# Launch by other queues and engines, and moved steps in the recurrence and the last projection of a transformer kernel

## The edit

At launch, ScalarE's queue loads the vector of gains (GpSimd's did), ScalarE runs a one-column copy before it waits for them, ScalarE makes the high part of the second weight tile, and TensorE takes two slabs of the first tile before the second tile (`lead=2`). In the recurrence, the copy that makes a head's first right-hand side is made right after the values' product, a few slots earlier. Two low parts ahead of cross attention's output projection, and three of the last projection, stand in other slots. The last projection's groups follow a list of steps instead of a line; the sums, root, spread, reload and output of half 0 stand three slots later. The last tile of half 1 is squared by ScalarE straight from PSUM into `N[:, 1, half(1)]`, VectorE copies it to `yt`, and its squares are not added by VectorE: TensorE sums both parts.

```diff
--- before.py
+++ after.py
@@ -362,7 +362,7 @@
 
         XO_EARLY = 2 * 2 * (KT - 2)
         XO_HIGH = [(XA_HEADS - 1, 21), (XA_HEADS - 1, 23), (XA_HEADS - 1, 25), (XA_HEADS - 1, 27), (XA_HEADS, 0), (XA_HEADS, 1)]
-        XO_LOW = XO_HIGH[0:4] + [(XA_HEADS, 5), (XA_HEADS, 6)]
+        XO_LOW = XO_HIGH[0:4] + [(XA_HEADS, 2), (XA_HEADS, 3)]
         XO_STEPS = ((0, 2), (1, 2), (11, 9), (14, 11), (17, 12), (27, 19), (30, 20), (31, XO_EARLY))
         N_GROUPS = 2 * KT * (KT - 1)
 
@@ -374,7 +374,7 @@
         SQ_FIN, SQ_FOX, SQ_FP = KT * NFIN, KT * NFOX, KT * (NFP + 1)
         ACC = {0: H[:, 2, :], 1: H[:, 3, :]}
 
-        FO_FROM, FO_TO = 4, 67
+        FO_STEPS = ((0, 4), (26, 49), (50, 91), (67, len(FO_GROUPS)))
         GO_FROM, GO_TO = 1, 62
 
         RET_LAG = {1: 10}
@@ -423,7 +423,10 @@
 
         def fo_groups(s):
 
-            return len(FO_GROUPS) * min(max(s - FO_FROM, 0), FO_TO - FO_FROM) // (FO_TO - FO_FROM)
+            for (a, first), (b, last) in zip(FO_STEPS, FO_STEPS[1:]):
+                if a <= s <= b:
+                    return first + (last - first) * (s - a) // (b - a)
+            return 0
 
         FO_MM, FO_ADDED = PART + KT - 1, PART
 
@@ -444,6 +447,8 @@
             return slice(c * HALF, (c + 1) * HALF)
 
         def half_squares(c, f):
+            if (c, f) == (1, KT - 1):
+                return N[:, 1, half(1)]
             return gp[f % 2][:, half(1 - c)] if c or f < KT - 2 else N[:, f % 2, half(c)]
 
         def parts_done(order, lo, hi):
@@ -563,7 +568,6 @@
         def _(pool):
             nc.gpsimd.memset(unit_col[:, :], 1.0).then_inc(eps_set, 1)
             nc.gpsimd.memset(eps[:, :], EPS).then_inc(eps_set, 1)
-            pool.dma_start(vec[:, :], vecs).then_inc(vec_loaded, 16)
             unit = unit_col[:, 0:1].rearrange("p (a b) -> p a b", a=1).broadcast_to([P, KT, P])
 
             def hi_slot(t, s, turn, d):
@@ -583,7 +587,9 @@
 
             pool.wait_ge(eps_set, 2)
             split_slot(0, 0, 1)
-            split_slot(1, 1, 1)
+            pool.wait_ge(w_hi_done, 2)
+            nc.gpsimd.tensor_tensor(wlo[1][:, :, :], raw[1][:, :, :], whi[1][:, :, :].bitcast(F32),
+                                    ALU.subtract).then_inc(w_split, 1)
             pool.dma_start(H[:, 3, :].bitcast(I32), positions.broadcast_to([P, S])).then_inc(pos_loaded, 16)
             for dst, src in ((const[:, :], consts), (row[:, :], rows.broadcast_to([P, N_SMALL])),
                              (small_raw[:, :, :], small_w), (poolw[:, :, :], pool_w)):
@@ -722,10 +728,11 @@
                         if among is not None:
                             among(s0 + 2 * k + c // HALF)
 
-            def gemm_pair(t, a_hi, a_lo, fresh, among=None, held=(0, 1), second=None):
+            def gemm_pair(t, a_hi, a_lo, fresh, among=None, held=(0, 1), second=None, lead=1):
 
                 n = 0
-                for k, b in [(k, b) for k in range(KT - 2) for b in range(2)] + [(k, b) for b in range(2) for k in (KT - 2, KT - 1)]:
+                order = [(k, b) for b in range(2) for k in range(lead)] + [(k, b) for k in range(lead, KT - 2) for b in range(2)]
+                for k, b in order + [(k, b) for b in range(2) for k in (KT - 2, KT - 1)]:
                     pe.wait_ge(h_lo_done, KT * fresh + k + 1)
                     if k == 0:
                         pe.wait_ge(w_split, t + b + 1)
@@ -832,9 +839,14 @@
             def half_sums(c):
 
                 pe.wait_ge(sq_added, SQ_FP + KT * (c + 1))
-                for n in range(4 * c, 4 * c + 4):
-                    at = c * HALF + n % 4
-                    last = mm(pa[:, at:at + 1], ck(N[:, 2, :], n), ones[:, 0:1], start=True, stop=True)
+                parts = (N[:, 2, :], N[:, 1, :])[0:1 + c]
+                for i, part in enumerate(parts):
+                    if i:
+                        pe.wait_ge(sq_ready, SQ_FP + 2 * KT)
+                    for n in range(4 * c, 4 * c + 4):
+                        at = c * HALF + n % 4
+                        last = mm(pa[:, at:at + 1], ck(part, n), ones[:, 0:1], start=(i == 0 and n == 4 * c),
+                                  stop=(i == c and n == 4 * c + 3))
                 last.then_inc(norm_mm, 1)
 
             def half_spread(c):
@@ -941,7 +953,7 @@
             for w in range(RET + 1):
                 among = ret_among(w)
                 if w == 0:
-                    gemm_pair(T_RET, hhi, hlo, HMIX, among)
+                    gemm_pair(T_RET, hhi, hlo, HMIX, among, lead=2)
                 for j in range(0 if w else 2, 4):
                     t = T_RET + 4 * w + j
 
@@ -1468,10 +1480,10 @@
                     for s in range(64):
                         among(s)
                         half_groups(fo_groups(s - 1), fo_groups(s))
-                        if s == 48:
+                        if s == 51:
                             pe.wait_ge(fx_s, NB * FOX)
                             half_sums(0)
-                        if s == 51:
+                        if s == 54:
                             half_spread(0)
             half_groups(fo_groups(63), len(FO_GROUPS))
             half_sums(1)
@@ -1551,8 +1563,9 @@
                     else:
                         if (c, f) == (1, KT - 1):
                             act.wait_ge(pe_slot, T_END)
-                        else:
-                            act.wait_ge(share_mm, FO_MM + FO_A + KT * c + f + 1)
+                            A(half_squares(c, f), gp[(FO_A + f) % 2][:, half(c)], ACT.Square).then_inc(sq_ready, 1)
+                            continue
+                        act.wait_ge(share_mm, FO_MM + FO_A + KT * c + f + 1)
                         A(yt[:, m, half(c)], gp[(FO_A + f) % 2][:, half(c)], ACT.Copy).then_inc(tile_out, 1)
                         act.wait_ge(tile_out, EV_FO + FO_A + (KT - FO_A) * c + m - FO_A + 1)
                     half_square(m, c, f)
@@ -1566,12 +1579,19 @@
             def nt(k):
                 return N[:, k % 2, :]
 
+            act.dma_start(vec[:, :], vecs).then_inc(vec_loaded, 16)
             act.wait_ge(eps_set, 2)
+            A(stat[:, 28:29], eps[:, 0:1], ACT.Copy)
             act.wait_ge(vec_loaded, 16)
 
             for k in range(KT):
                 act.wait_ge(x_loaded[k], 16)
                 A(hhi[:, k, :], xres[:, k, :], ACT.Copy, scale=vc("mix_g", k)).then_inc(h_hi_done, 1)
+                if k == 1:
+
+                    act.wait_ge(w_loaded[1], 16)
+                    act.wait_ge(w_hi_done, 1)
+                    A(whi[1][:, :, :], raw[1][:, :, :], ACT.Copy).then_inc(w_hi_done, 1)
             for k in range(KT):
                 square(NMIX, k, xres[:, k, :])
             act.wait_ge(const_loaded, 64)
@@ -2124,9 +2144,9 @@
                         half_out(fo_groups(s - 1), fo_groups(s))
                         if s in (24, 47):
                             hi_half(s // 47)
-                        if s == 48:
+                        if s == 51:
                             half_root(0)
-                        if s == 49:
+                        if s == 52:
                             act.wait_ge(spilled, 2 * 16 * KT)
                             for k in range(KT):
                                 act.dma_start(xres[:, k, :], x_spill[k]).then_inc(x_loaded[k], 16)
@@ -2814,6 +2834,10 @@
                     dve.wait_ge(gd_kdec, g + 1)
                     V.tensor_tensor(chunks(N[:, 3, :]), chunks(pb), by_token(chunks(pb), by_head[:, g % 2, K_NORM, :]),
                                     ALU.mult).then_inc(gd_vb, 1)
+                    dve.wait_ge(gd_vb, g + 1)
+                    if g:
+                        dve.wait_ge(ch_vn_mm, NB * g)
+                    V.tensor_copy(rhs_r[:, :], ck(N[:, 3, :], 0)).then_inc(ch_r, 1)
                 if s == level_at(w) + (6 if w in (1, 2) else 4):
 
                     dve.wait_ge(gd_growth, g + 1)
@@ -2823,16 +2847,11 @@
                 if s >= at and (s - at) // 3 < NB:
                     n = (s - at) // 3
                     u, col = NB * g + n, n * GDN + g
-                    if (s - at) % 3 == 0:
-                        if u:
-                            dve.wait_ge(ch_vn_mm, u)
-                        if n == 0:
-                            dve.wait_ge(gd_vb, g + 1)
-                            V.tensor_copy(rhs_r[:, :], ck(N[:, 3, :], 0)).then_inc(ch_r, 1)
-                        else:
-                            dve.wait_ge(ch_ks, (NB - 1) * g + n)
-                            V.scalar_tensor_tensor(rhs_r[:, :], pa[:, 0:P], tiny[:, 10, col:col + 1], ck(N[:, 3, :], n), ALU.mult,
-                                                   ALU.add).then_inc(ch_r, 1)
+                    if (s - at) % 3 == 0 and n:
+                        dve.wait_ge(ch_vn_mm, u)
+                        dve.wait_ge(ch_ks, (NB - 1) * g + n)
+                        V.scalar_tensor_tensor(rhs_r[:, :], pa[:, 0:P], tiny[:, 10, col:col + 1], ck(N[:, 3, :], n), ALU.mult,
```

(24 more changed lines are left out.)

## The program it belongs to

```python
# first block
h = rmsnorm(x, mix_norm_g); q, k, v, g, u = split(h @ w_in)
y_ret  = silu(g) * head_rmsnorm(retention(rope(q), rope(k), v), ret_gn_g)
y_pool = pool_mixer(u, pool_w, pool_scale)
x = x + concat([y_ret, y_pool]) @ w_out
x = x + cross_attn(rmsnorm(x, xa_norm_g), rmsnorm(mem, mem_norm_g), xa_wq, xa_wkv, xa_wo)
x = x + conv_glu_ffn(rmsnorm(x, ffn_norm_g), ...)
x = rmsnorm(x, final_norm_g)
# second block: a gated delta rule layer, then one of forgetting attention
h = x + rms_norm(gdn_mixer(rms_norm(x, gdn_pre_norm), ...), gdn_post_norm)
#   in gdn_mixer, per head and chunk, in order of the chunks:
#   v_new = T @ (v_beta - k_beta exp(g) S);  o = q S + attn v_new;  S = decay * S + k_dec^T v_new
k, v, c = shared_kv(h, kv_norm, kv_w, ...)
o = fox_attention(rms_norm(q), k, v, c) * silu(z)     # q, z = rms_norm(h, fox_pre_norm) @ fox_w_in
out = h + rms_norm(o @ fox_w_out, fox_post_norm)      # the last projection, the last norm, the output
```

## The kernel as it stood

| | us |
|---|---|
| median of three runs | 2837.64 (2837.1 to 2842.71) |
| the profiled execution's own time | 2843.11 |
| its span in the trace | 2841.3 |
| TensorE matmuls, busy | 2776.9 (98%) |
| TensorE weight loads, busy | 2241.6 (79%) |
| VectorE, busy | 1537.2 (54%) |
| GpSimd, busy | 1024.9 (36%) |
| ScalarE, busy | 850.7 (30%) |
| share of TensorE in the chain that ended last | 92% |

### Its profile

The page is one execution under the profiler, slowest core; times in us unless marked ns, Lnnn a source line. Parts: engine busy times, 40 slices in busy tenths (PEclk is TensorE's granted clock), DMA queues, the critical chain, the costliest instruction groups (busy, mean ns, idle before and its releaser), DMA issues.

```text
span 2841.3 us, 34859 instructions
## 1 busy us (share of the span) xinstructions
PE 2776.9 (98%) x13830; PEld 2241.6 (79%) x13830; DVE 1537.2 (54%) x1966; ACT 850.7 (30%) x1295; POOL 1024.9 (36%) x470
## 2 busy tenths in 40 slices
PE   8999999999999999999999999999998999999997
PEld 6887787767888888888878888888876777777776
DVE  7345652224766655555766666666635444444445
ACT  4322222322100000000144554455534333333432
POOL 4334343224343444434422222222335333333235
PEclk9999999999999999999999999999998999999998
DMA  3012231001111111111222222222222111111114
GB/s 148 30 45 74 97 104 45 30 30 45 45 52 45 45 51 45 44 52 44 74 90 76 66 69 68 65 70 63 70 97 82 38 38 45 40 43 38 38 41 155
DMA packets 99156, 173.04 MB, mean 61 GB/s; under 512 B 30640, under 2 KB 60240, under 8 KB 98896
## 3 DMA queue, kind: packets, MB, share of 16 engines
q1 hardware_dynamic: 91312, 144.92, 15.7%
q10 hardware_dynamic: 7200, 24.19, 2.3%
q0 software_dynamic: 512, 2.07, 0.2%
HBM read 152.21 MB, written 18.94 MB: 60 GB/s over the span
## 4 chain that ended last, share of the span: by engine, by line
PE 92%; DVE 4%; issue 2%; ACT 1%; DMA 0%; POOL 0%; ACTq 0%; DVEq 0%; SPq 0%; POOLq 0%
PE gemm L703 20%; PE gemm L704 20%; PE gemm L705 20%; PE small L705 3%; PE small L704 3%; PE small L703 3%; PE small L876 2%; PE small L1403 2%; PE small L1381 2%; PE small L1391 1%; PE small L1255 1%; PE gemm L822 1%; PE small L989 1%; PE small L1242 1%; PE small L1009 1%
## 5 line engine op out<-in xcount | busy, mean ns | idle before, releaser
L703 PE MATMUL gemm<-h_hi,w_hi 128*128 128x512 f32 x2560 | 1075.8, 420 | 29.9 <-DVE h_lo L2213 12.1
L704 PE MATMUL gemm<-h_lo,w_hi 128*128 128x512 f32 x2560 | 1013.1, 396 | 0.0
L705 PE MATMUL gemm<-h_hi,w_lo 128*128 128x512 f32 x2560 | 1012.9, 396 | 0.0
L572 POOL TENSOR_TENSOR w_hi<-w_raw,unit_col 128x1024 fp32r<-128x1024 f32 x180 | 353.8, 1965 | 1437.1 <-PE gemm L705 1186.1
L703 PEld LDWEIGHTS gemm<-h_hi,w_hi 128*128 128x128 f32 x2560 | 484.0, 189 | 137.6 <-issue 16.5
L705 PEld LDWEIGHTS gemm<-h_hi,w_lo 128*128 128x128 f32 x2560 | 481.9, 188 | 117.0
L704 PEld LDWEIGHTS gemm<-h_lo,w_hi 128*128 128x128 f32 x2560 | 484.2, 189 | 99.7 <-issue 6.5
L581 POOL TENSOR_TENSOR w_lo<-w_raw,w_hi 128x1024 fp32r<-128x1024 f32 x164 | 444.4, 2710 | 17.5 <-DVE w_lo L2369 4.9
L668 POOL TENSOR_TENSOR w_hi<-w_raw,unit_col 128x1024 fp32r<-128x1024 f32 x32 | 60.6, 1894 | 328.0 <-PE gemm L705 328.0
L2477 DVE TENSOR_TENSOR norm<-gemm,norm 128x1024 f32<-128x1024 f32 x44 | 53.9, 1225 | 191.8 <-PE gemm L705 188.1
L703 PE MATMUL small<-act_hi,w_hi 128*128 128x512 f32 x352 | 139.0, 395 | 0.0
(11 more groups left out here) (439 smaller groups left out, 3899.8 us busy)
## 6 DMA issues: line engine op xcount, KB each, us to landing
w_raw<-w_stream SPq DMA_DIRECT2D x201, 512.0 KB, 3.2
x_spill<-xres ACTq DMA_DIRECT2D x16, 512.0 KB, 2.6
xres<-x_t SPq DMA_DIRECT2D x8, 512.0 KB, 8.5
xres<-x_t ACTq DMA_DIRECT2D x8, 512.0 KB, 4.6
xres<-g_rows SPq DMA_DIRECT2D x8, 512.0 KB, 4.0
norm<-g_rows SPq DMA_DIRECT2D x8, 512.0 KB, 3.8
mt_plane<-xres SPq DMA_DIRECT2D x8, 512.0 KB, 3.2
xres<-t_plane SPq DMA_DIRECT2D x8, 512.0 KB, 4.1
```

Source lines behind the costliest of these rows:

```text
L572: nc.gpsimd.tensor_tensor(whi[d][:, :, :], raw[s][:, :, :], unit, ALU.mult).then_inc(w_hi_done, 1)
L703: mm(dst, w_hi, a_hi, start=first, stop=False)
L704: mm(dst, w_hi, a_lo, start=False, stop=False)
L705: return mm(dst, w_lo, a_hi, start=False, stop=last)
```

## A guess before measuring

TensorE, busy for 98% of the span, was taken to bound the kernel. The terms 2.2 + 3.8 + 1.3 + 1.8 + 0.4 gave 9.5 us off 2837.6, so 2828.1; predicted was 2828.5 us, range 2824 to 2834.

## Timing with the edit

About level: a run takes 0.19% less time than it did.

| | before | after |
|---|---|---|
| median, 12 runs each | 2839.56 us (2837.02 to 2842.71) | 2834.57 us (2830.92 to 2836.91) |
| ratio, 95% interval | | 0.9981 [0.9972, 0.9990] |
| a later pair of the same two kernels, 10 and 6 runs | 2842.37 us (2838.30 to 2843.27) | 2831.99 us (2831.22 to 2837.23) |
| ratio, 95% interval | | 0.9966 [0.9954, 0.9979] |
| span of the profiled execution | 2841.3 us | 2830.4 us |

The change is faster, by 5.0 us in the first pair and by 10.4 in the later one. The prediction was 9.5 off 2837.6, so 2828.1 us, put at 2828.5, with a range to 2834: the first measured time lies 0.6 us outside, at about half the gain. The 2837.6 were the median of three runs; the twelve of this pair put the kernel before at 2839.56.

A forecast was written before the change was run, and what follows sets the result against it.

The forecast's parts named there:

- The launch: Kernel start: gains by another queue and an early table load bring the first matmul from 12.11 to near 9.9, 2.2 us gained.
- Half 0's sums: Middle of the last projection: sums three slots later remove about 2.4 us of wait and 1.8 of slow matmuls, counted 3.8.
- The end: Kernel end: squaring straight from PSUM and summing two parts on TensorE take copy and last add off the path, 1.3 us.
- The recurrence: Recurrence: the early first right-hand side removes most of 2.3 us in four waits, counted as 1.8 us gained.
- The moved low parts and the new pace: Low parts in other slots and the projection's new pace: worth perhaps 0.4 us together.
- its way to the other side: Last projection: denser early groups reach unready low parts and weight tiles; three waits give some 12 us back, for 2840 us.

## Looking back

### Why the prediction was right in direction and off in size

The forecast was 9.5 us less, as the sum of five terms; measured were 5.0 us less in twelve runs each (2839.56 to 2834.57) and 10.4 in a later pair (2842.37 to 2831.99). The main cause of the gain is that TensorE's long waits are gone or shorter at three places, with most of the slow matmuls behind them: 2.25 us ahead of cross attention's output projection are gone, 2.11 + 1.43 us at the beginning of the last projection are 1.86, and 2.86 us for the sums of the first half of the tokens (half 0) in its middle are 0.12. What ate up a large part of it is one new wait: in the last projection the reload of the residual (8 x 512 KB) goes out 1.1 us ahead of a weight tile and not 9.6, so that the tile's last piece lands 10.7 us after its issue instead of 5.7, and TensorE waits 2.3 to 3.5 us for it in the four traces with the reload there. From VectorE's mask for the last head (the start of its softmax) to the last projection matmul it takes 126.4 and 126.5 us without the change, 121.3 to 125.5 with it (123.8 on average), and 119.0 and 119.6 with nothing but the reload moved three slots earlier or two later. So the stage gained 2.7 us on average of these traces and gains 7.2 without the collision, which costs 4.5. How much of that the timed runs show is less sure: with the reload moved two slots later the median was 0.9 us lower, 2831.13 against 2831.99, which is not resolved. With the reload three slots earlier it was 2831.06 on another chip, 2.9 below the 2833.95 of the changed kernel with the first right-hand side's copy back in its old place; the changed kernel itself did not run on that chip.

Point by point:

- **The launch, 2.2 us forecast: the cause right, the size too large.** The first matmul starts 1.2 us earlier, at 10.88 and not 12.11 us, where 9.9 was forecast. The gains and the table load are out of the way, but the first high part then waits for the activations until 6.73, and the first low part took 2.84 us, not the 1.27 of one that runs alone; GpSimd's split (2.35 us) ran beside it. The trace of before had this already: the same low part took 2.57 us there beside a split. This agrees with the Trainium skill's "GPSIMD Engine Reference", section Specifications, which has GpSimd share its SBUF interfaces with VectorE, in contention where VectorE's instruction has two SBUF inputs, as this one does. The split itself began at 7.39 and not at 6.78 as the forecast took it, since GpSimd's work on the first weight tile started at 5.42 instead of 4.82; why that tile came later is open. Seven to twelve matmuls behind the first run at the lower clock, so that the launch as a whole gains 0.9 to 1.9 us in five traces.
- **Half 0's sums, 3.8 us forecast: right in cause and about in size, though a reading behind it was wrong.** The 4.9 us in two waits were taken for one place; 2.86 of them stood at half 0's sums and 2.04 at half 1's, at the end of the projection. The wait of 2.86 us is 0.12, and the eight or nine matmuls at the lower clock behind it are gone in every trace with the new slot. They had been there in both traces with the old one. The wait and eight matmuls at 0.19 us each make 4.3 us; 1.27 of them come back some 3 us further on, in two new waits for VectorE's additions.
- **The end, 1.3 us forecast: right.** From the last projection matmul's start to the root it was 3.5 us and is 2.2, in all six traces where the last tile is squared straight from PSUM.
- **The recurrence, 1.8 us gained forecast: wrong, it costs about 0.9.** The step that failed took the wait that a matmul shows for the path. The first right-hand side of each head was copied earlier because TensorE waited 0.58 us for it in four heads. These waits stood in front of a path that ends later: `v_new`, which TensorE's next matmul reads, stands on ScalarE behind a step of 1.15 us that waits for VectorE's eviction of the tile before. With the copy early TensorE waits 1.21 us for `v_new` in each of the four heads, and the copy's 0.23 us delay the eviction. With the copy alone put back, the stage was 0.9 us shorter again in its trace.
- **The moved low parts and the new pace, 0.4 us forecast: much too small.** The two low parts ahead of cross attention's output projection are worth 2.5 to 3.4 us: TensorE waited 2.25 for the first of them at 584 us, and with these two slots alone that wait is gone. It stood in the list of waits, 3.0 us in two, and was not followed to its place. Of the 3.4 us, some 0.9 go with the lower clock behind it, which one of the two traces with the wait has. In the last projection the beginning waited 2.11 + 1.43 us and ran nine matmuls slowly; now it waits 1.86 and runs at the full clock in five of six traces.
- **What was not in the sum at all: the reload.** The prediction did name weight tiles that come late, as its way to the other side, but put it down to the denser groups early on. The step that failed put the reload at nothing, without a reason; the tile that came late stands in the second half, right behind it. Counted from the last head's mask the reload goes out when it did (96.0 us, 96.2 before), but the shorter waits ahead of it bring the next weight tile's issue from 105.8 to 97.1 us, right behind it. Moving the reload alone, two slots later or three earlier, took the wait down to 0.6 us or to none. "DMA: Bandwidth & Descriptors" of the Trainium skill, section Issuing engines are not separate DMA queues, says that transfers from several engines' queues run on the same 16 DMA engines and interleave; the trace agrees, with a piece on SyncE's queue held to 10.7 us by a reload on ScalarE's.
- **The range** ended 0.6 us below the first measured median. It left no room for a term of the wrong sign beside a new wait, and it was set from 2837.6 us, a median of three runs that lay 1.9 us below that of the twelve. That the later pair's 10.4 comes near the 9.5 is luck: the terms for the launch and the recurrence were too large, the one for the moved low parts too small, and the reload was missing.

By stages of the traces the sum is: launch 0.9 to 1.9, output projection of cross attention 2.5 to 3.4, recurrence -0.9, last projection 2.7, end 1.3, in all 6.5 to 8.4 us. It lies between the two measured gains, 5.0 and 10.4. Why they are 5 us apart wasn't settled: in the later pair the kernel before was 2.8 us slower and the changed one 2.6 faster. The lower clock comes and goes from one execution to the next; two traces of the changed kernel, 2830.4 and 2835.4 us long, are 5 us apart themselves, 3.5 of them in the last projection.

### What to carry to other kernels

Before a step is moved because an engine waits for it, look at what the next instruction behind it waits for: a wait taken away in front of a longer one is only given another name. When a large transfer is moved by a few slots, or the work around it gets faster, look at the other queues' issues at its time; one that is needed next should go out ahead of it, or the bulk be through by then. Follow each wait of 2 us or more to its place before it is left out of the sum, and compare two kernels by stages and in more than one trace when they differ by less than their own spread.

### What the runs showed of the hardware

- **One kernel's executions lie up to 6 us apart, and the granted clock goes with it.** Of the changed kernel's twelve, the spans at a mean clock of 0.993 were 2829.1 to 2830.4 us, those at 0.991 were 2834.0 and 2835.1. The two traces of it differ in this: one has twelve matmuls of the last projection at 1.2 GHz (granted clock 0.57 of full speed from 2808 to 2816 us), 0.43 us apart instead of 0.233, behind a wait of 3.13 us, and the other has none behind the wait at the same place, there 2.34 us.
- **The same wait isn't always followed by the lower clock.** Behind 2.34 us of waiting none of the matmuls was slow, behind 3.28 five, behind 3.47 six, behind 3.13 twelve. The waits of 2.11 + 1.43 to 1.62 us and of 2.86 us were followed by it in both traces that had them, those of 1.86 us in one of six, for three matmuls. The wait of 2.25 us ahead of cross attention's output projection was followed by it in one of the two traces that had it.
- **A weight tile's piece of 320 KB took 2.3 to 3.5 times as long beside a reload of 8 x 512 KB:** 3.4 us with the reload 1.7 us behind it, 7.8 with the reload 0.1 us behind the tile's first piece, 10.7 to 11.9 with the reload 2.5 us ahead of it, and 5.7 and 5.4 us with the reload 10.9 and 12.1 us ahead.
- **Two low parts of 128 x 1024 took 4.05 us together where GpSimd worked on a weight tile beside them, and 2.35 us where it didn't,** as at 582 us before and 577 us after. GpSimd's instruction took 2.81 us there instead of 1.89.
